# Attention of a two-block transformer: the probabilities divided by their sum on VectorE, in place of reciprocals spread over the output

## The edit

Each step's probabilities are multiplied by the reciprocals of their sums in place, on VectorE, in a new `weights(s)`. TensorE waits for each of the four heads (`probs_scaled`) before it transposes it. The spread on TensorE, its copy on ScalarE and the buffer `share` go; the output is only halved on its way out of PSUM. The exponential of the sink is taken in every step, on four heads, where it was taken in every second, on eight.

```diff
 
         def turn_probs(s):
             n = s // 4
-            pe.wait_ge(S("probs_ready"), 4 * s + 4)
             if s >= 1:
                 pe.wait_ge(S("pt_copied"), 2 * s)
             if s == 0:
                 pe.wait_ge(S("ya_ready"), 8)
             for i in range(4):
-                if i == 2 and s >= 2 and s % 2 == 0:
-                    pe.wait_ge(S("share_copied"), s // 2)
+                pe.wait_ge(S("probs_scaled"), 4 * s + i + 1)
                 for half in halves(n):
                     at = (i % 2) * 256 + half * P
                     mm = nc.tensor.transpose(ps[:, 4 + i // 2, at:at + P],
...
                                           start=(half == halves(n)[0]), stop=(half == 1))
             mm.then_inc(S("weighed"), 1)
 
-        def spread_shares(half):
-
-            pe.wait_ge(S("share_ready"), half + 1)
-            if half == 2 * BLOCKS - 1:
-                pe.wait_ge(S("gate_scaled"), 16)
-            else:
-                pe.wait_ge(S("pt_copied"), 4 * half + 4)
-            stat = att_stat[:, half // 2 % 2, 4, :]
-            for k in range(4):
-                for odd in range(2):
-                    h = 8 * (half % 2) + 2 * k + odd
-                    mm = nc.tensor.matmul(ps[odd * HD:(odd + 1) * HD, share_bank(half), k * P:(k + 1) * P],
-                                          stat[:, h:h + 1].broadcast_to([P, HD]), const("ident", P), start=True, stop=True)
-            mm.then_inc(S("share_spread"), 1)
-
         STEPS = 4 * BLOCKS
         scores(0)
         for s in range(STEPS):
             parts = gate_parts(s)
             if parts:
                 gate_part(*parts[0])
-            if s and s % 2 == 0:
-                spread_shares(s // 2 - 1)
             if s + 1 < STEPS:
                 scores(s + 1)
             turn_probs(s)
-            if s == STEPS - 1:
-                spread_shares(2 * BLOCKS - 1)
             if len(parts) > 1:
                 gate_part(*parts[1])
             weigh(s)
...
             for i in range(4):
                 t = scores_sb[:, (s % 2) * 4 + i, keys]
                 activate(t, t, ACT.Exp, bias=stat(s, 1)[:, i:i + 1], accum_out=stat(s, 2)[:, i:i + 1]).then_inc(S("probs_ready"), 1)
-            if s % 2:
-                act.wait_ge(S("sink_offset"), s // 2 + 1)
-                part = att_stat[:, n % 2, 3, 8 * (s // 2 % 2):8 * (s // 2 % 2) + 8]
-                activate(part, part, ACT.Exp).then_inc(S("sink_part"), 1)
+            act.wait_ge(S("sink_offset"), s + 1)
+            activate(stat(s, 3), stat(s, 3), ACT.Exp).then_inc(S("sink_part"), 1)
 
         def copy_probs(s):
             n = s // 4
...
                 v = lambda t: t.rearrange("p (h c t) -> p h c t", h=2, c=2)[:, :, (0 if n else 1):, :]
                 activate(v(pt_sb[:, i, :]), v(ps[:, 4 + i, :]), ACT.Copy).then_inc(S("pt_copied"), 1)
 
-        def copy_shares(half):
-
-            act.wait_ge(S("share_spread"), half + 1)
-            if half >= 2:
-                act.wait_ge(S("o_scaled"), half - 1)
-            activate(share[:, half % 2, :], ps[:, share_bank(half), :], ACT.Copy).then_inc(S("share_copied"), 1)
-
         def y2_high(k):
 
             act.wait_ge(S("y2_sum"), k // 4 + 1)
...
             if s == STEPS - 1:
                 y2_high(0)
                 y2_high(1)
-            if s and s % 2 == 0:
-                copy_shares(s // 2 - 1)
             copy_probs(s)
-            if s == STEPS - 1:
-                copy_shares(2 * BLOCKS - 1)
             if s and gate_done_in(s - 1):
                 gate(gate_done_in(s - 1))
         for k in range(2, KT):
...
             dve.wait_ge(S("scores_taken"), 4 * s + 4)
             hs = slice(4 * g, 4 * g + 4)
             vec.tensor_scalar(stat[:, 1, hs], stat[:, 0, hs], -1.0, None, ALU.mult).then_inc(S("max_negated"), 1)
-            if g % 2:
-                dve.wait_ge(S("max_negated"), s + 1)
-                hs = slice(4 * g - 4, 4 * g + 4)
-                vec.tensor_tensor(stat[:, 3, hs], sinks[:, hs], stat[:, 1, hs], ALU.add).then_inc(S("sink_offset"), 1)
-
-        def shares(half):
+            dve.wait_ge(S("max_negated"), s + 1)
+            vec.tensor_tensor(stat[:, 3, hs], sinks[:, hs], stat[:, 1, hs], ALU.add).then_inc(S("sink_offset"), 1)
+
+        def weights(s):
+
+            n, g = s // 4, s % 4
+            stat, hs = att_stat[:, n % 2], slice(4 * g, 4 * g + 4)
+            keys = slice(0 if n else P, 2 * P)
+            dve.wait_ge(S("probs_ready"), 4 * s + 4)
+            dve.wait_ge(S("sink_part"), s + 1)
+            link(vec.tensor_tensor(stat[:, 2, hs], stat[:, 2, hs], stat[:, 3, hs], ALU.add))
+            link(vec.reciprocal(stat[:, 4, hs], stat[:, 2, hs]))
+            for i in range(4):
+                t = scores_sb[:, (s % 2) * 4 + i, keys]
+                vec.tensor_scalar(t, t, stat[:, 4, 4 * g + i:4 * g + i + 1], None, ALU.mult).then_inc(S("probs_scaled"), 1)
+
+        def outputs(half):
 
             n, i = half // 2, half % 2
-            stat, hs = att_stat[:, n % 2], slice(8 * i, 8 * i + 8)
-            dve.wait_ge(S("probs_ready"), 8 * half + 8)
-            dve.wait_ge(S("sink_part"), half + 1)
-            link(vec.tensor_tensor(stat[:, 2, hs], stat[:, 2, hs], stat[:, 3, hs], ALU.add))
-            vec.reciprocal(stat[:, 4, hs], stat[:, 2, hs]).then_inc(S("share_ready"), 1)
-
-        def outputs(half):
-
-            n, i = half // 2, half % 2
-            dve.wait_ge(S("share_copied"), half + 1)
             dve.wait_ge(S("weighed"), 2 * half + 2)
-            vec.scalar_tensor_tensor(qT[:, 4 * i:4 * i + 4, n * P:(n + 1) * P], ps[:, 6 + i, :].rearrange("p (k t) -> p k t", k=4), 0.5,
-                                     share[:, i, :].rearrange("p (k t) -> p k t", k=4), ALU.mult, ALU.mult).then_inc(S("o_scaled"), 1)
+            vec.tensor_scalar(qT[:, 4 * i:4 * i + 4, n * P:(n + 1) * P], ps[:, 6 + i, :].rearrange("p (k t) -> p k t", k=4), 0.5,
+                              None, ALU.mult).then_inc(S("o_scaled"), 1)
 
         def pool_gated(k):
             dve.wait_ge(S("gate_tanh"), k + 1)
...
             return vec.tensor_tensor(qT[:, k, tok], qT[:, k, tok], ya[:, k, tok], ALU.add)
 
         maxima(0)
+        weights(0)
         for s in range(STEPS):
             if s and gate_done_in(s - 1):
                 gate_scale(gate_done_in(s - 1))
-            if s and s % 2 == 0:
-                shares(s // 2 - 1)
             if s + 1 < STEPS:
                 maxima(s + 1)
             if s and s % 2 == 0:
...
             elif s >= 2 and gate_done_in(s - 2) in (6, 7):
                 pool_gated(gate_done_in(s - 2))
 
+            if s + 1 < STEPS:
+                weights(s + 1)
             for k in {9: (0, 1), 10: (2, 3), 11: (4,), 13: (5,), 14: (6,), 15: (7,)}.get(s, ()):
                 dve.wait_ge(S("gate_tanh"), 9 + k)
                 dve.wait_ge(S("o_scaled"), 4)
...
                 order.wait()
                 dve.wait_ge(S("o_scaled"), 2 * BLOCKS - 1)
                 attention_gated(slice(0, 4), slice(2 * P, T)).then_inc(S("y2_sum"), 1)
-        shares(2 * BLOCKS - 1)
         order.wait()
         order.done(attention_gated(slice(4, KT), slice(2 * P, 3 * P)))
 
```

More of the change, by code:

```diff
@@ L189, in build_program @@
                 ("ada_acc_1", [P, 512], F32)],
-               [("kd", [P, BLOCKS, 2 * P], F32), ("v2", [P, BLOCKS, P], F32), ("pt_sb", [P, 2, 512], F32),
-                ("share", [P, 2, 512], F32)])
+               [("kd", [P, BLOCKS, 2 * P], F32), ("v2", [P, BLOCKS, P], F32), ("pt_sb", [P, 2, 512], F32)])
     M = {}
@@ L225, in build_program @@
     sb("region_mixers_and_ffn", [P, 96 * 256])
-    norm_sq, norm_acc, norm_root, norm_rinv, norm_t, g_e, g_z, g_att, g_qe, ada_acc_1, kd, v2, pt_sb, share = N.values()
+    norm_sq, norm_acc, norm_root, norm_rinv, norm_t, g_e, g_z, g_att, g_qe, ada_acc_1, kd, v2, pt_sb = N.values()
     hc_hi, hc_lo, ys_hi, ys_lo, p1, p2, yg_hi, yg_lo = (M[k] for k in (
@@ L391, in pool_unit @@
         return FIRST["pool"] + p if p < 4 else FIRST["pool_late"] + p - 4
-    def share_bank(half):
-        return 1 if half == 2 * BLOCKS - 1 else 5
     def gate_parts(s):
```

## What the kernel has to compute

```python
def swa_sink_attention(q, k, v, sinks):
    ...
    s = jnp.where(mask, s, -jnp.inf)
    sink = sinks.astype(jnp.float32).reshape(1, N_KV_HEADS, GQA_GROUP, 1, 1, 1)
    m = jnp.maximum(jnp.max(s, axis=-1, keepdims=True), sink)
    p = jnp.exp(s - m)
    denom = jnp.sum(p, axis=-1, keepdims=True) + jnp.exp(sink - m)
    probs = (p / denom).astype(v.dtype)
    out = jnp.einsum('bhgnqk,bnkhd->bnqhgd', probs, vb)
    return out.reshape(B, S, Q_WIDTH)
...
        g_pool, g_attn = gates[..., :D_MODEL], gates[..., D_MODEL:]
        ...
        x = x + (g_pool * a + g_attn * b) @ w_out[l]
```

## The kernel as it stood

| | before |
|---|---|
| median of three runs | 1454.78 us |
| profiled execution: its time / its span | 1455.9 us / 1454.1 us |
| mean granted TensorE clock | 0.975 |
| TensorE (PE) busy | 1381.8 us, 95% |
| VectorE (DVE) busy | 890.4 us, 61% |
| ScalarE (ACT) busy | 398.3 us, 27% |
| GpSimd (POOL) busy | 837.8 us, 58% |
| chain that ended last | PE 84%, DVE 7%, issue 4%, ACT 2%, POOL 2% |

### Its profile

The page is one execution under the profiler, slowest core; times in us unless marked ns, Lnnn a source line. Parts: engine busy times, 40 slices in busy tenths (PEclk is TensorE's granted clock), DMA queues, the critical chain, the costliest instruction groups (busy, mean ns, idle before and its releaser), DMA issues.

```text
span 1454.1 us, 19719 instructions
## 1 busy us (share of the span) xinstructions
PE 1381.8 (95%) x6923; PEld 1113.5 (77%) x6923; DVE 890.4 (61%) x1274; ACT 398.3 (27%) x757; POOL 837.8 (58%) x651
## 2 busy tenths in 40 slices
PE   6899989989699999999999999999799999999998
PEld 4577768878388888888877888777588888888887
DVE  4575597763666666673118799645775888887000
ACT  3531224322422222211003202355423333332000
POOL 1232534426476666667765777533357777777664
PEclk8899999989899999999999999999999999999999
DMA  9356322112133333345332233221133333333332
GB/s 354 129 188 199 78 56 60 59 44 73 29 87 101 91 97 101 94 132 165 100 103 73 81 94 87 73 59 44 29 102 87 89 99 101 90 97 94 91 94 83
DMA packets 224459, 142.05 MB, mean 98 GB/s; under 512 B 5611, under 2 KB 211088, under 8 KB 224400
## 3 DMA queue, kind: packets, MB, share of 16 engines
q1 hardware_dynamic: 221333, 136.45, 31.3%
q10 hardware_dynamic: 3067, 4.78, 1.0%
HBM read 139.12 MB, written 2.10 MB: 97 GB/s over the span
## 4 chain that ended last, share of the span: by engine, by line
PE 84%; DVE 7%; issue 4%; ACT 2%; POOL 2%; DMA 0%; POOLq 0%; SPq 0%; DVEq 0%; ACTq 0%
PE ps L553 25%; PE ps L554 24%; PE ps L555 24%; PE ps L845 2%; DVE norm_acc L1698 1%; POOL w_lo L516 1%; PE ps L1088 1%; PE ps L1104 1%; PE ps L1117 1%; DVE SS L1991 1%; ACT h_hi L1198 1%; PE ps L639 1%; DVE xT L2162 1%; POOL w_hi L513 1%; PE ps L607 1%
## 5 line engine op out<-in xcount | busy, mean ns | idle before, releaser
L516 POOL TENSOR_TENSOR w_lo<-raw,w_hi 128x1024 fp32r<-128x1024 f32 x213 | 535.4, 2514 | 17.8
L553 PE MATMUL ps<-h_hi,w_hi 128*128 128x512 f32 x1064 | 426.4, 401 | 11.9 <-DVE h_lo L1719 7.0
L555 PE MATMUL ps<-h_hi,w_lo 128*128 128x512 f32 x1064 | 418.5, 393 | 0.0
L554 PE MATMUL ps<-h_lo,w_hi 128*128 128x512 f32 x1064 | 418.4, 393 | 0.0
L512 POOL TENSOR_TENSOR w_hi<-raw,cst 128x16 fp32r<-128x16 f32 x213 | 63.9, 300 | 569.0 <-PE ps L555 496.6
L553 PEld LDWEIGHTS ps<-h_hi,w_hi 128*128 128x128 f32 x1064 | 201.9, 190 | 64.2 <-issue 17.2
L555 PEld LDWEIGHTS ps<-h_hi,w_lo 128*128 128x128 f32 x1064 | 201.9, 190 | 43.5
L513 POOL TENSOR_SCALAR w_hi<-raw 128x1008 fp32r<-128x1008 f32 x213 | 232.7, 1093 | 0.0
L554 PEld LDWEIGHTS ps<-h_lo,w_hi 128*128 128x128 f32 x1064 | 202.2, 190 | 39.8
L2080 DVE SCALAR_TENSOR_TENSOR f_acc<-ps,par,f_acc 128x441 f32<-128x441 f32 (+2 forms) x176 | 122.3, 695 | 50.2 <-ACT f_acc L1198 27.9
L553 PE MATMUL ps<-f_hi,w_hi 128*128 128x512 f32 x352 | 138.4, 393 | 0.5 <-POOL w_lo L516 0.5
(11 more groups left out here) (301 smaller groups left out, 1918.1 us busy)
## 6 DMA issues: line engine op xcount, KB each, us to landing
raw<-in_w_up SPq DMA_DIRECT2D x88, 512.0 KB, 3.7
raw<-in_w_in SPq DMA_DIRECT2D x59, 512.0 KB, 3.8
raw<-in_w_down SPq DMA_DIRECT2D x32, 512.0 KB, 3.7
ada_first<-in_w_ada SPq DMA_DIRECT2D x8, 1024.0 KB, 10.2
raw<-in_w_out SPq DMA_DIRECT2D x16, 512.0 KB, 3.6
v_tok<-in_w_ada SPq DMA_DIRECT2D x14, 512.0 KB, 6.3
raw<-in_w_down SPq DMA_DIRECT2D x16, 384.0 KB, 3.3
ada<-in_w_ada SPq DMA_DIRECT2D x10, 512.0 KB, 4.6
```

The source lines that it names most:

```text
L516: pool.tensor_tensor(w_lo[:, slot % 2, :], raw[:, slot, :], w_hi[:, slot % 2, :].bitcast(F32), ALU.subtract).then_inc(S("lo_split"), 1)
L553: nc.tensor.matmul(dst, lhs_hi, rhs_hi, start=first, stop=False)
L554: nc.tensor.matmul(dst, lhs_hi, rhs_lo, start=False, stop=False)
L555: return nc.tensor.matmul(dst, lhs_lo, rhs_hi, start=False, stop=last)
```

## Expected

The prediction took TensorE to bound the attention steps. Losses at the start, steps 9 to 13 and the end, less the removed spreads, gave 3.5 + 3 + 3.5 - 6 = 4 us: 1454.8 + 4.0 = 1458.8 us, range 1453 to 1464.

## Measured

Change in run time: +1.3%.

The changed kernel takes 1473.93 us, the median of four runs (1470.38 to 1476.96), against 1454.79 us (1454.73 to 1457.96): a ratio of 1.0129, 95% interval 1.0110 to 1.0149, or 19 us more. The profiled execution, the longest of the four (1476.96 us), has a span of 1475.2 us against 1454.1 us, so differences read from the traces add up to 21 us.

What follows compares the result with a forecast made beforehand.

Steps and rivals of the forecast that it cites:

- the gain of the removed matmuls: TensorE, steps 2 to 12: six spreads of 1.09 us (16 matmuls each) leave the path, about 6 us saved.
- the net loss of the last two steps: Steps 14 and 15: last spread and wait go, but large gating and ScalarE's sum follow step 15's weights; 3.5 us net.
- The start: Step 1: weights stand behind seven gatings of 4.30 us and step 0's weights, and may wait for GpSimd's split; 3.5 us lost.
- the middle: Middle steps: about 1.2 us of slack covers the new VectorE stage, so most of them pay nothing.
- steps 9 to 13: VectorE's gatings of finished tiles now follow the weights, next maxima slip, splits fall on some multiplications; 3 us lost.
- The stage itself: VectorE, each step, between exponentials and transposes: a sum, a reciprocal and four multiplications of 256 columns, estimated at 1.2 us.
- such a hold in its rows: VectorE multiplication of four columns took 1.97 us, ending with GpSimd's split begun at 933.13; cited for the start.

## Afterwards

### Why the prediction was wrong

The forecast was 1458.8 us, with a range of 1453 to 1464; measured were 1473.93 us, 19 us more than before and not 4. The direction was right, the gain of the removed matmuls was right, and the net loss of the last two steps was about right. The start was put at about half of what it cost, and the middle, where almost all steps were to pay nothing or little, lost 15 us.

The main cause, as the runs show it: the change puts a stage on VectorE right ahead of TensorE's transposes, a sum, a reciprocal and four multiplications a step, 1.14 us for the four undisturbed, and GpSimd's splits of weight tiles hold it. With ten splits cut short, the changed kernel took 1453.3 us (0.9986 of before), and the kernel before 1450.24 us (0.9969). So the splits cost 0.0143 (20.8 us) with the change and 0.0031 (4.5 us) without it: some 16 of the 19 us arise only where the change and whole splits are together. Most of it is the multiplications: with the splits whole and the multiplications cut to four columns the changed kernel took 1453.62 us (1.0001), and its middle steps were nearly as short as with short splits.

The marks place it. The columns are the time from the first scores to the transposes of step 2, from there to step 12, from there to step 13, and on to the last product:

| us | start | step 2 to 12 | step 12 to 13 | step 13 to last product |
|---|---|---|---|---|
| before | 18.34 | 73.24 | 6.78 | 15.75 |
| changed | 24.98 | 80.07 | 9.91 | 18.91 |
| changed, short splits | 18.18 | 68.12 | 6.78 | 18.84 |
| before, short splits | 16.56 | 73.23 | 6.79 | 14.25 |
| changed, multiplications of four columns | 19.61 | 69.40 | 6.75 | 17.95 |
| changed, gatings moved | 19.89 | 80.25 | 6.82 | 19.59 |

1. The removal of the matmuls that spread the reciprocals was put at 6 us for six spreads. This held: from step 2 to 12 the changed kernel is 5.1 us shorter when the splits are short (68.12 against 73.23 us), five spreads at 1.02 us each, and the sixth lies in the start. Leaving 14 of 16 matmuls out of each of the eight spreads of the kernel before gained 6.0 us (interval 2.9 to 8.9).

2. "In the middle steps there is about that much slack, so most of them pay nothing", with 3 us for steps 9 to 13. This is the step that failed. The slack is there: with short splits TensorE didn't wait for VectorE once from step 2 to step 13, so the gatings behind the weights cost nothing either. (The stage itself, put at 1.2 us, took 1.55 us undisturbed, 1026.25 to 1027.80 us in step 12.) But it doesn't cover the holds. With whole splits the way from step 2 to step 13 took 89.98 us, with short ones 74.90: 15.1 us lost, 13.2 of them waits of TensorE, against a forecast of 3. Of the 15.1, 6.4 fall before the transposes of step 8 (46.72 against 40.31 us from step 2), where the forecast had nothing. In steps 4, 7 and 10 a split began while the multiplications ran; in steps 7 and 10 one was held by the copy to `w_hi` and the next by the 2.34 us for `w_lo`, four took 4.08 us and TensorE waited 1.99 us. Step 13 waited 3.02 us, its sum and its multiplications held. Step 12 waited 2.72 us, and there it was not the multiplications: the negation of the maxima was held for 2.11 us, and the exponentials and the stage came late behind it. The prediction had such a hold in its rows, 1.97 us for a multiplication of four columns, but sized it for the start alone; for steps 9 to 13 it said that splits would fall on some multiplications and left that within the 3 us. TensorE frees a weight tile after every third gate part, and a step has two parts, so two splits fall in every three steps: in steps 1, 4, 7, 10 and 13 one met the multiplications, in steps 3, 6, 9 and 12 one met the sum or the negation. That could have been laid over the steps from the timeline.

3. The start was put at 3.5 us and cost 6.6 us net, 7.7 us if the spread of 1.02 us that went from there is counted back. The cause was right: moving the seven gatings behind the weights gave 5.1 us back. What followed was sized too small. The late weights met a split (3.48 us for four multiplications), TensorE waited 1.72 and 1.96 us, and then ran at a granted clock of 0.50, 1.2 GHz, from 938 to 944 us. A gate part took 4.1 us there and 2.3 us in step 0: with the product behind it, about 2.3 us of the 6.6 are the clock.

4. The last two steps were put at 3.5 us net, and from the transposes of step 13 on the changed kernel lost 3.2 us (18.91 against 15.75), with short splits about the same (18.84), so the order of work was sized well. (Against the kernel before with short splits, 14.25, it is 4.6 us.) A low clock at the end is in both kernels, 0.56 from 1049 to 1058 us in the changed one and 0.50 from 1033 to 1037 us in the one before. Moving ScalarE's last copy ahead of the two `y2_hi` tiles took the 4.42 us wait down to 0.69 us and raised another of 2.35 us; the time did not fall (1476.1 us).

On the hold itself, the Trainium skill, "SBUF — State Buffer", section "Who interferes with whom", says that VectorE and GpSimd share one pair of SBUF ports as an exclusive lock, which a `tensor_scalar` in a two-port mode takes, and which a VectorE instruction with two SBUF inputs contends for against a GpSimd instruction that reads SBUF; the other "fully blocks". The traces agree: the fourth multiplication ended at 986.9 us, 0.15 us behind the split that began at 984.45 us, and a sum of four columns from two SBUF operands was held until its split ended and took 1.75 us. In the trace of the kernel before, ScalarE's exponentials, and VectorE's maxima, which take their scores from PSUM, kept their 0.50 and 0.48 us beside splits. On the clock, the Trainium skill, "TensorE: Matmul & The Clock Gate", section "What's actually happening", names two levels, 1.2 and 2.4 GHz, with the lower one after idleness; the 0.50 behind the waits of step 1 agrees.

What stays open: the changed kernel is 2.5 us above the kernel before when both have short splits, with intervals that overlap; how the loss of the middle divides between held multiplications and other held instructions was read from one trace and not tested apart; and how much of the 19 us is the lower clock was worked out from rows for the start only.

### What to carry to other kernels

An elementwise stage that moves onto VectorE must be priced with GpSimd's work beside it: lay GpSimd's long instructions over the place in the step where the new instructions will stand, and look at each meeting for what it holds. Here the slack of the middle steps covered the undisturbed stage, and, in steps 6 and 9, all but 0.2 us of it with the sum held for 1.7 us; it did not cover four multiplications held for 4.08 us, nor, in step 12, a negation held for 2.11 us ahead of the exponentials. Instructions that were there before count too, once the change has moved them. When one row shows such a hold, look for everything else the change puts in its way, and add a share for TensorE's clock behind the new waits, as rows at the lower level price it.

### What was not expected of the hardware

- VectorE and GpSimd take turns between instructions: of four multiplications in a row, the third took 1.12 us in place of 0.35 beside one GpSimd instruction, and the next GpSimd instruction, 2.34 us long, began before the fourth. A run of four costs two holds, 4.08 us in place of 1.14 us.
- Small instructions are held as long as large ones: beside a split a sum of 128x4 elements, 0.16 us otherwise, took up to 2.3 us, and a negation of 128x4, 0.17 us otherwise, 2.11 us.
- Behind waits of 1.72 and 1.96 us, with 0.43 us of matmuls between them, the granted clock was 0.50 from 938 to 944 us. The same first wait, 3.02 us in step 0, was followed by a clock of 1.00 in the changed kernel (928.7 to 932.0 us) and of 0.59 in the run with the gatings moved (927.2 to 931.4 us), so one wait of a given length can cost clock in one run and none in another.
